# Row-tiled prompt scores, six more slots for feed-forward weights, and the values' room given out by head kind

### Which function is being tuned?

```python
# prompt: 1024 rows, sample: 64 rows on a cache of 2048; all float32
n = rms_norm(x, norm_attn_g)
qd, kd, vd, qs, ks, vs = project(n, w_in)
# differential attention: 4 heads, two 64-dim maps each, 128-dim values
s = einsum('bqhmd,bkhmd->bhmqk', qf, kf) * 64 ** -0.5
p = softmax(where(visible, s - slope * dist, NEG_INF))
od = rms_norm((p[:, :, 0] - lam * p[:, :, 1]) @ vd) * subln_g * (1 - lam_init)
# stick-breaking attention: 8 heads of 64
z = einsum('bqhd,bkhd->bhqk', qs, ks) * 64 ** -0.5
a = where(causal, exp(log_sigmoid(z) + sum_after(log_sigmoid(-z))), 0)
osb = a @ vs
h = x + concat(od, osb) @ w_out
m = rms_norm(h, norm_ffn_g)
y = rms_norm(h + (silu(m @ w_gate) * (m @ w_up)) @ w_down, norm_final_g)   # D_FF 2816
```

### Which lines change?

The split of prompt keys and queries is taken out, with its buffers and semaphores. The two 64-row maps of a differential head, or two stick-breaking heads, are now scored by one call as plain float32 matmuls of 64 rows each, on rows 0 to 63 and 64 to 127 of the array, into two sides of PSUM (two banks each). Stick-breaking heads are scored two per step. Six units of SBUF (`ring_c`) are added, which take the first six feed-forward units. The differential half of the columns of `v` becomes four places that are given to weights after the fourth differential head, the stick-breaking half four places after the last head; in them a unit lies as two halves of 512 words in two row blocks.

```diff
-    for head in range(AT_SAMPLE + 1, NH):
-        scored_at[head - 3] = [(head, 0)]
+    for head in range(AT_SAMPLE + 1, NH, 2):
+        scored_at[head - 3] = [(head, 0), (head + 1, 0)]
...
+    def side(n):
+        head, j = items[n]
+        return (head - AT_SAMPLE - 1) % 2 if HEADS[head][0] == "s" else j % 2
...
-            k_parts = attention_only("k_parts", [P, K_PARTS, 2, SEQ], F32R)
-            q_parts = attention_only("q_parts", [P, KD, 2, 2, OWN], F32R)
+            q_all = attention_only("q_all", [P, KD, OWN])
...
+            ring_c = attention_only("ring_c", [P, AHEAD, UNIT])     # AHEAD = 6
...
-        later = list(range(len(first) + EARLY, len(first) + len(kv_places))) + early_kv + list(range(4))
+        later = list(range(V_DIFF, V_STICK)) + list(range(len(first) + EARLY, V_LAST + 1))
+        later += list(range(V_STICK, len(first) + len(kv_places))) + early_kv + list(range(4))
...
                 elif len(first) + EARLY <= place_of[i] < len(first) + K_PLACES:
-                    sp.wait_ge(k_low_done, 2 * (last_word // T + 1))
-                elif place_of[i] == len(first) + K_PLACES:
+                    sp.wait_ge(*tile_scored(min(last_word // T, KD - 1)))
+                elif place_of[i] == V_DIFF:
+                    sp.wait_ge(o_done, HEADS_D)
+                    sp.wait_ge(t["kv_stored"], 64)
+                elif place_of[i] == V_LAST:
+                    sp.wait_ge(o_done, AT_SAMPLE + 2)
+                elif place_of[i] == V_STICK:
                     sp.wait_ge(o_done, NH + 1)
...
-                for m in range(2):
-                    pool.wait_ge(k_high_done, 2 * u + m + 1)
-                    hi = k_parts[map_rows(m), u % K_PARTS, m].bitcast(F32)
-                    nc.gpsimd.tensor_tensor(k_parts[map_rows(1 - m), u % K_PARTS, m], kT[map_rows(m), u, 0:SEQ], hi,
-                                            ALU.subtract).then_inc(k_low_done, 1)
...
-                pe.wait_ge(q_low_done, u + 1)
-                pe.wait_ge(k_low_done, 2 * u + m + 1)
-                for part in range(2):
-                    for b in range(SEQ // BANK):
-                        last = nc.tensor.matmul(scores_of(n)[:, b * BANK:(b + 1) * BANK], q_parts[:, u, m, part],
-                                                k_parts[:, u % K_PARTS, m, b * BANK:(b + 1) * BANK], start=(part == 0),
-                                                stop=(part == 1))
-                last.then_inc(scored, 1)
+                u = key_tile(head)
+                item_freed_if_any(side_user[n + 1])
+                pe.wait_ge(q_made, u + 1)
+                for b in range(SEQ // BANK):
+                    for m in range(2):
+                        rows = map_rows(m)
+                        last = nc.tensor.matmul(scores_of(n + m)[:, b * BANK:(b + 1) * BANK], q_all[rows, u],
+                                                kT[rows, u, b * BANK:(b + 1) * BANK], start=True, stop=True)
+                        if b == SEQ // BANK - 1:
+                            last.then_inc(scored, 1)
```

More of the change, by code:

```diff
@@ L522, in attend_and_feed @@
     U_SCORES = 4
-    K_PARTS = 2
     SAMPLE_PARTS = [(a, min(2 * BANK, LIVE - a)) for a in range(0, LIVE, 2 * BANK)]
@@ L538, in attend_and_feed @@
     item_of = {item: n for n, item in enumerate(items)}
+    def side(n):
+        head, j = items[n]
+        return (head - AT_SAMPLE - 1) % 2 if HEADS[head][0] == "s" else j % 2
+    side_user = [max([m for m in range(n) if side(m) == side(n)], default=None) for n in range(len(items))]
     slots = {}
@@ L553, in attend_and_feed @@
     NG = len(groups)
-    key_tiles_at = {-1: [(2, 0), (2, 1), (3, 0), (3, 1)], 1: [(4, 0), (4, 1), (5, 0), (5, 1)],
-                    AT_SAMPLE: [(6, 0), (6, 1)], AT_SAMPLE + 2: [(7, 0)], AT_SAMPLE + 3: [(7, 1)]}
     last_group = {head: G for G, (head, _) in enumerate(groups)}
@@ L568, in attend_and_feed @@
     EXTRA = 2
+    AHEAD = 6
     SPLIT, FF_SLOTS, FF_BANKS = 6, 4, 6
@@ L628, in attend_and_feed @@
         lam_prod = diagonals[:, 0:2 * 64].rearrange("p (a n) -> p a n", a=2)
-        q_raw = aT[:, :, 0]
         q_read, zeroed = sem("q_read"), sem("zeroed")
-        q_made, q_high_done, q_low_done = sem("q_made"), sem("q_high_done"), sem("q_low_done")
-        k_high_done, k_low_done = sem("k_high_done"), sem("k_low_done")
+        q_made = sem("q_made")
         unit_used = sem("unit_used")
@@ L664, in attend_and_feed @@
         kv_places = [kT.rearrange("p k n -> p (k n)")[:, r * UNIT:(r + 1) * UNIT] for r in range(K_PLACES)]
-        kv_places += [v[:, r * UNIT:(r + 1) * UNIT] for r in range(NT)]
-        EARLY = K_PARTS * 2
+        v_blocks = v.rearrange("p (b n) -> p b n", n=UNIT)
+        kv_places += [v[:, (NT - 1) * UNIT:NT * UNIT]]
+        kv_places += [v_blocks[:, b:b + 2, half * HALF:(half + 1) * HALF] for half in range(2) for b in range(0, NT - 1, 2)]
+        EARLY = HEADS_D
         early_kv = list(range(len(first), len(first) + EARLY))
-        later = list(range(len(first) + EARLY, len(first) + len(kv_places))) + early_kv + list(range(4))
+        V_LAST = len(first) + K_PLACES
+        V_DIFF, V_STICK = V_LAST + 1, V_LAST + 1 + (NT - 1) // 2
+        later = list(range(V_DIFF, V_STICK)) + list(range(len(first) + EARLY, V_LAST + 1))
+        later += list(range(V_STICK, len(first) + len(kv_places))) + early_kv + list(range(4))
         SPARE, U_SPARE = len(first) + len(kv_places), U_Q + 4
         places = first + kv_places + [sq[:].rearrange("p k n -> p (k n)")[:, 0:UNIT]]
-        place_of = [(i - (i > U_SPARE)) % len(first) if i < U_FF else later[(i - U_FF) % len(later)] for i in range(NU)]
+        ahead = list(range(len(places), len(places) + AHEAD))
+        places = places + [ring_c[:, r] for r in range(AHEAD)]
+        place_of = [(i - (i > U_SPARE)) % len(first) if i < U_FF else later[(i - U_FF - AHEAD) % len(later)] for i in range(NU)]
+        for place in ahead:
+            place_of[U_FF + place - ahead[0]] = place
         place_of[U_SPARE] = SPARE
@@ L692, in source, with halves, stored @@
             return t[name][i - start]
+        def halves(x):
+            return x.rearrange("p (a n) -> p a n", a=2)
+        def stored(i):
+            x, n = places[place_of[i]], source(i).shape[1]
+            return x[:, :, 0:n // 2] if V_DIFF <= place_of[i] < len(first) + len(kv_places) else halves(x[:, 0:n])
         def unit(i, n=P):
@@ L739, in scores_of @@
         def scores_of(n):
-            return ps[:, 2 * (n % 2):2 * (n % 2) + 2].rearrange("p b n -> p (b n)")
+            return ps[:, 2 * side(n):2 * side(n) + 2].rearrange("p b n -> p (b n)")
         def item_freed(eng, n):
@@ L768, in score_made, with tile_scored @@
             return scored, sum(not (HEADS[h][0] == "sample" and SAMPLE_PARTS[b][0] < PAST) for h, b in items[:n + 1])
+        def tile_scored(u):
+            return score_made(max(n for n, (head, _) in enumerate(items) if head != AT_SAMPLE and key_tile(head) == u))
         @block.sync
@@ L783, in _ @@
                 elif place_of[i] == early_kv[0]:
-                    sp.wait_ge(k_low_done, 2 * EARLY)
+                    sp.wait_ge(*tile_scored(EARLY - 1))
                     sp.wait_ge(*score_made(item_of[AT_SAMPLE, len(SAMPLE_PARTS) - 1]))
@@ L788, in _ @@
                     last_word = (place_of[i] - len(first) + 1) * UNIT - 1
-                    sp.wait_ge(k_low_done, 2 * (last_word // T + 1))
-                elif place_of[i] == len(first) + K_PLACES:
+                    sp.wait_ge(*tile_scored(min(last_word // T, KD - 1)))
[5 more added lines that the diff above has]
+                elif place_of[i] == V_STICK:
                     sp.wait_ge(o_done, NH + 1)
-                x = source(i)
-                sp.dma_start(places[place_of[i]][:, 0:x.shape[1]], x).then_inc(unit_loaded[place_of[i]], 16)
+                sp.dma_start(stored(i), halves(source(i))).then_inc(unit_loaded[place_of[i]], 16)
                 for place, table, name, loaded in TABLES:
@@ L806, in to_rstd @@
                 nc.gpsimd.tensor_tensor(x, x, t["neg_half"][0:x.shape[0], 0:x.shape[1]], ALU.pow).then_inc(rstd_done, 1)
[L809 to L813, removed]
-                for m in range(2):
-                    pool.wait_ge(k_high_done, 2 * u + m + 1)
-                    if u or m:
-                        pool.wait_ge(k_low_done, 2 * u + m)
-                    hi = k_parts[map_rows(m), u % K_PARTS, m].bitcast(F32)
-                    nc.gpsimd.tensor_tensor(k_parts[map_rows(1 - m), u % K_PARTS, m], kT[map_rows(m), u, 0:SEQ], hi,
-                                            ALU.subtract).then_inc(k_low_done, 1)
-            pool.wait_ge(k_low_done, 2 * KD)
+            to_rstd(o_stats[:, 0, 1], head_ms, head_rstd)
             to_rstd(o_stats[0:OWN_S, 1, 1], head_ms, head_rstd, 2)
@@ L832, in _ @@
                 if f >= 1:
+                    if f == 1:
+                        pool.wait_ge(ff_lo_done, AHEAD)
```

(57 more changed lines are left out.)

### What does the profiler show before the change?

How to read it: one execution, slowest core, us unless ns; L and a number is a source line. 1 busy time by engine, 2 the same in 40 slices (tenths; PEclk the granted TensorE clock), 3 DMA queues, 4 the chain that set the end, 5 groups by cost and what they waited for, 6 DMA issues and landing times. The chain is left out here.

```text
span 486.3 us, 7446 instructions; the slowest of 8 cores (477.7 to 486.3 us)
## 1 busy us (share of the span) xinstructions
PE 448.5 (92%) x3007; PEld 391.6 (81%) x3007; DVE 269.7 (55%) x427; ACT 217.8 (45%) x347; POOL 111.0 (23%) x89
## 2 busy tenths in 40 slices
PE   6897999999999999999859597799989999999994
PEld 6797999999888778878716184477989999999993
DVE  2897231622200030006964377799286999999982
ACT  5961002100111231114586676274576777776861
POOL 0556110000100000005225610630002544542000
PEclk8888999989999999999997799799988888888996
DMA  7954011221300060005985698970499999996001
GB/s 195 328 168 129 8 39 43 63 68 44 108 1 0 0 211 6 1 0 165 316 260 192 199 342 218 327 268 1 133 306 336 347 320 317 343 341 243 2 1 46
DMA packets 23586, 78.27 MB, mean 161 GB/s; under 512 B 2816, under 2 KB 4864, under 8 KB 23424
## 3 DMA queue, kind: packets, MB, share of 16 engines
q1 hardware_dynamic: 23104, 76.22, 48.6%
q0 software_dynamic: 448, 1.57, 0.9%
HBM read 75.66 MB, written 2.13 MB: 160 GB/s over the span
## 5 line engine op out<-in xcount | busy, mean ns | idle before, releaser
L418 PE MATMUL ps_kv<-xg_hi,w_hi 128*128 128x364 f32 (+1 forms) x192 | 67.4, 351 | 8.1 <-DVE kT L343 3.3
L419 PE MATMUL ps_kv<-xg_lo,w_hi 128*128 128x364 f32 (+1 forms) x192 | 66.2, 345 | 0.0
L1499 PE MATMUL ps_attend<-hg,ff_hi 128*128 128x272 f32 x352 | 61.6, 324 | 1.2 <-DVE hg L1233 1.2
L494 PE MATMUL ps_kv<-w_lo,xg_hi 128*128 128x512 f32 (+1 forms) x144 | 56.5, 393 | 0.0
L493 PE MATMUL ps_kv<-w_hi,xg_hi 128*128 128x512 f32 (+1 forms) x144 | 56.5, 392 | 0.0
L495 PE MATMUL ps_kv<-w_hi,xg_lo 128*128 128x512 f32 (+1 forms) x144 | 56.5, 392 | 0.0
L1499 PEld LDWEIGHTS ps_attend<-hg,ff_hi 128*128 128x128 f32 x352 | 52.8, 219 | 1.5 <-DVE hg L1233 1.4
L819 POOL TENSOR_TENSOR k_parts<-kT,k_parts 64x1024 fp32r<-64x1024 f32 x16 | 41.5, 2594 | 36.5 <-ACT k_parts L915 34.6
L260 ACT ACTIVATE v<-ps_kv,rstd_col 128x512 f32<-128x512 f32 (+1 forms) x18 | 12.4, 688 | 80.9 <-PE ps_kv L495 80.9
L309 DVE TENSOR_TENSOR w_lo<-ring_a,w_hi 128x1024 fp32r<-128x1024 f32 (+1 forms) x16 | 21.2, 1338 | 47.0 <-ACT w_hi L236 46.8
L418 PEld LDWEIGHTS ps_kv<-xg_hi,w_hi 128*128 128x128 f32 x192 | 39.1, 204 | 10.0 <-DVE w_lo L309 3.6
(11 more groups left out here) (184 smaller groups left out, 799.4 us busy)
## 6 DMA issues: line engine op xcount, KB each, us to landing
kT<-in_w_gu SPq DMA_DIRECT2D x18, 512.0 KB, 16.1
v<-in_w_gu SPq DMA_DIRECT2D x18, 512.0 KB, 15.3
ring_a<-in_w_kv SPq DMA_DIRECT2D x14, 512.0 KB, 4.4
ring_a<-in_k_cache SPq DMA_DIRECT2D x11, 512.0 KB, 7.3
ring_a<-in_v_cache SPq DMA_DIRECT2D x8, 512.0 KB, 8.5
ring_a<-in_w_gu SPq DMA_DIRECT2D x8, 512.0 KB, 15.3
v<-in_x_t SPq DMA_DIRECT2D x7, 544.0 KB, 11.5
kT<-in_w_down SPq DMA_DIRECT2D x7, 512.0 KB, 11.6
```

The costliest lines, as they stand in the source:

```text
L418: nc.tensor.matmul(out, w[0], xg_hi[:, k, a:a + n], start=(k == 0), stop=False)
L419: nc.tensor.matmul(out, w[0], xg_lo[:, k, a:a + n], start=False, stop=False)
L494: nc.tensor.matmul(out, x[0], w[1], start=False, stop=False)
L1499: nc.tensor.matmul(ps[:, bank, 0:2 * TOK], w[:, e], x[:, e], start=(begins and e == 0), stop=False)
```

### What were the times without the change?

| | |
|---|---|
| median of 3 runs | 487.56 us (485.45 to 487.71) |
| the profiled execution | 488.13 us, span 486.3 us (slowest core, core 6) |
| spans of the cores | 477.7 to 486.3 us |
| busy: PE, DVE, ACT, POOL | 448.5, 269.7, 217.8, 111.0 us |
| moved by DMA | 78.27 MB, mean 161 GB/s |

### What was expected?

No engine was full where the change acts: attention was a relay, with TensorE standing during GpSimd's work. Idle and half-clock time plus 4 us for stick-breaking gave 15 us, less 2 for the key cache: 13 off, 474.5 us, range 465 to 483.

### What happened to the run time?

Change in run time: -0.67%.

The changed kernel took 484.33 us (median of 20 runs) against 487.5 us before: a ratio of 0.9933, with a 95% interval of 0.9917 to 0.9949. It is faster by 0.7%, some 3.3 us, and not by the 13 us of the forecast. Core spans in the profiled execution go from 470.6 to 482.9 us (477.7 to 486.3 before). In some executions of each kernel the cores of a die show a lower granted clock and the time is longer; the ratios here compare executions without that, and where most executions of a kernel had it, stages stand in place of its time.

What follows compares the result with a forecast made beforehand.

Steps and rivals of the forecast that it cites:

- the first and largest term: Attention around 250 and 270 us: without GpSimd's step, TensorE idle of 3.7 and 5.0 us and 2.5 us half clock go.
- only 2 us were given back for the key cache: TensorE waits 9.9 us for the key cache; earlier scores free ring slots but the load stays, so 2 us lost.
- The prediction's slower rival: Row tiles run in turn, 25 us, at halved clock; transfers still pace the sample's scores: 491 us; chance of slower 0.05.
- The stick-breaking term: Stick-breaking heads: another 4 us off, an estimate, since GpSimd's later tiles, 12 maps, also lie in that stretch.
- That row tiles overlap: Prompt scores: if pairs of row tiles overlap, 12 us against 20 us before; counted as nothing, since TensorE isn't the limit.
- That earlier weights bring nothing: Gate and up stage: slots fill the transfer hole from 330 to 340, but VectorE is busy 20.00 of 20 us: zero.

Runs made afterwards that it cites:

- the scores' part alone: Changed kernel without the six added slots and with the places in the values' room as before, row-tiled scores kept, split still out: 483.05 us, ratio 0.9863.

### Why was the prediction wrong?

The prediction gave 13 us off (474.5 us, range 465 to 483); 3.3 us were measured (484.33 against 487.5).

The step that failed is the first and largest term, 11.2 us. It read TensorE's idle time around 250 and 270 us (3.7 and 5.0 us, and 2.5 us of half clock) as GpSimd's doing, because GpSimd was busy in the same windows. It was the key cache. TensorE of the kernel before in that stretch (start, length, and in brackets its idle time just before and what ended it):

```profile
251.53 1.05 PE L1321 MATMUL ps_attend<-ring_a,q_far 128*32 128x512 f32 x2 [1.58 <-DMA ring_a<-in_k_cache]
254.78 1.06 PE L1321 MATMUL ps_attend<-ring_a,q_far 128*32 128x512 f32 x1 [2.20 <-DMA ring_a<-in_k_cache]
...
275.03 1.91 PE L1321 MATMUL ps_attend<-ring_a,q_far 128*32 128x512 f32 x2 [5.05 <-DMA ring_a<-in_k_cache]
```

Behind the last of these waits TensorE's granted clock is 0.50 of full speed; after the change there is still a wait of 4.5 us there, and 0.54 behind it.

**Taking the GpSimd split away could not shorten that stretch, because six ring slots still decided when the sample's keys arrived.** A half of the sample's scores needs eight key units of 512 KB, so the last two could only be loaded once the second half had begun to free slots. With the change the sample's scores ended 56.4 us after the first query matmul, 54.9 before; with the ring widened from 6 to 12 slots and nothing else but the early feed-forward units given up, they ended at 48.7 us and the kernel took 472.59 us (ratio 0.963). With 8 slots they ended at 48.6 us, and with the split put back beside 8 slots at 48.2 us: the split costs nothing there.

The warning stood in a row that the prediction itself used: 9.9 us of TensorE's idle time were ended by a transfer of the key cache, and the three waits above are 8.8 us of them. So the same time was counted as GpSimd's, and only 2 us were given back for the key cache; the rest of the 11.2 us went with it. With this term at zero, and stick-breaking as forecast, the sum would have been about 4 us. The prediction's slower rival had this half right, that transfers still set the pace of the sample's scores, but tied it to row tiles running one after the other, which they did not.

A smaller loss wasn't foreseen: the pair of scores takes all four score banks of PSUM, and the next score waits until VectorE has read them. TensorE's wait for that reading at the second half of the sample's scores went from 0.4 to 2.7 us, and the stretch between the halves grew from 7.8 to 10.7 us. Scored one at a time on alternating banks the wait was 1.3 and the stretch 9.3 us, but the kernel reached the output projection no sooner. The Trainium skill, TensorEngine Tiling (Array Packing), Restrictions and Gotchas, says that row tiling raises the pressure on PSUM; this stretch agrees.

The stick-breaking term, 4 us, was right in size: first to last scan went from 39.5 to 34.9 us. That was in part luck, as it was put down to 12 GpSimd subtractions, of which only four lie in that stretch, and its mechanism was only half seen. With 8 slots, the split put back as dead work delayed the output projection by 5.2 us, all of it behind the sample's value product. There TensorE waited 2.3 us for GpSimd's tile, and VectorE itself was slowed beside GpSimd: three scans took 4.4 to 4.5 us in place of 2.3, one subtraction 3.2 in place of 1.2. The prediction had no such slowing.

That row tiles overlap was right: four float32 matmuls of 64 rows and 512 columns, eight records of about 0.6 us, fit into 1.99 us. That earlier weights bring nothing was right as far as these runs resolve it: the hole in the transfers was filled (share 0.99, before 0.01), and from the first gate matmul to the end the kernel took 122.5 us against 123.3 with the scores' part alone. VectorE was busy 20.00 of 20 us either way.

What stays open is the smallest part. The time of one score at a time, 480.23 us, and of the scores alone, 483.05 us, were not taken beside the whole change, so differences of some us between these three are not settled; the stages say that there are hardly any.

### What carries over to other kernels?

When two engines look busy in the same gap, take the wait that ends last, and ask what would hold the gap open if the other were gone; if a transfer ends part of it, follow its issue back to the slot that it waited for. Memory that a change sets free should go to the ring that stalls: the six slots were worth nothing that could be resolved as early feed-forward units and about 11 us, up to the output projection, as room for the caches. A stage whose consumer needs eight units at a time wants more than six slots: for the sample's scores eight did as much as twelve (end at 48.6 and 48.7 us, 56.4 with six).

### What did the runs show of the hardware?

In the kernel before, GpSimd's subtraction and VectorE's scan and subtraction, each of which reads two operands from SBUF, shut each other out. Core 6, in order of time (start, length; the GpSimd line merges two subtractions):

```profile
305.13 7.14 POOL L819 TENSOR_TENSOR k_parts<-kT,k_parts 64x1024 fp32r<-64x1024 f32 x2
...
305.69 4.43 DVE L1110 TENSOR_TENSOR_SCAN z<-z,stick_sb 128x1024 f32<-128x1024 f32 x1
...
310.16 3.19 DVE L1113 TENSOR_TENSOR z<-z 128x1024 f32<-128x1024 f32 x1
```

Alone, VectorE's scan takes 2.29 us and its subtraction 1.23; beside GpSimd they take 4.43 and 3.19. The two GpSimd subtractions took 2.85 and 4.14 us, where one alone takes 2.35. They fit turns: GpSimd's first ended at 307.98, the scan 2.14 us after it (310.12), GpSimd's second 2.15 us after that (312.27), VectorE's subtraction another 1.08 us later (313.35), each step a little under the length alone. Two scans and two subtractions of this core were stretched, by 7.4 us together. The Trainium skill, SBUF — State Buffer, Who interferes with whom, says that a VectorE instruction with two SBUF inputs contends with a GpSimd instruction that reads SBUF, and calls the port pair that the two share an exclusive lock; this trace agrees, with 4.43 us in place of 2.29.

Row tiles overlapped even when the program gave all matmuls of one tile first and those of the other after them: two items one after the other took the same 1.99 us as an interleaved pair (eight records of 0.59 to 0.69 us, in pairs that start about 0.01 us apart).
